# Splitting the late expert weights in the merge instead of in the recurrence, and running the recurrence's levels on the unmasked factor

## The chip, the cores and the metric

The kernel runs on one core of a Trainium2 chip. The metric is device microseconds of one launch, taken as the median of several runs. Engines are named as the profile names them: PE is TensorE (PEld its weight loads), DVE is VectorE, ACT is ScalarE, POOL is GpSimd, SP is SyncE, which here only issues DMA transfers.

## The reference

One inference step of one decoder layer, for a prompt of 1024 rows and 8 sample sequences of 8 rows, width 1024, everything in f32:

```python
def trunk_layer(x, p, x_prev, wkv0, ret0, pos0, ...):
    mix, wkv1, ret1 = hybrid_mixer(x, x_prev, wkv0, ret0, pos0, ...)  # one input projection, RWKV-7 heads, retention heads, W_out
    h = layer_norm(ALPHA * x + mix, ln1_g, ln1_b)
    ffn = hier_moe(h, ...)                                            # top group of 4, then 2 of its 4 experts
    h = layer_norm(ALPHA * h + ffn, ln2_g, ln2_b)
    ple = einsum(p, w_ple) * sigmoid(einsum(h, w_ple_gate))
    return h + rms_norm(ple, ple_norm_g), x[:, -1], wkv1, ret1

def step(S, inp):                                                     # rwkv7_scan, per row and head
    sa = einsum('bhvk,bhk->bhv', S, -kk_t)
    S = S * w_t[:, :, None, :] + sa[..., None] * (kk_t * a_t)[:, :, None, :] + v_t[..., None] * k_t[:, :, None, :]
    return S, einsum('bhvk,bhk->bhv', S, r_t)
```

The 16 experts have weights of 1024x512 and 256x1024 each.

## The kernel before, in words

**Stages.** The kernel goes through six stages with a barrier between them: `project` (the input projection, 0 to 321 us of the profile), `mixer` (the recurrence of both head groups, 324 to 878), `merge` (W_out, residual, layer norm and router logits, 878 to 1015), `route`, the experts, and `finish` (to 1512). The rows are in nine tiles of 128: tiles 0 to 7 are the prompt, tile 8 (NT) holds the 64 sample rows.

**Expert splits.** TensorE multiplies the large products in f16, with every f32 operand split in a high and a low f16 part: `split_hi` (L199, a scaled copy on ACT) and `split_lo` (L204, on DVE: operand minus high part). The expert weights don't depend on the rows, so they are split ahead of their use, in 96 chunks of 128x1024 f32 (512 KB), from the input `wx` into pairs in DRAM, `ws`, of the same size. 61 chunks go with the projection (POOL loads them at L338 and stores the pairs at L332, a ring of four; ACT `pair_hi_at` at L372, DVE `pair_lo_at` at L408, one chunk for each of the projection's 72 steps from step 8 on). The other 35 go with the mixer, five in each of tiles 0 to 6. There the raw chunk lies in s0T and the pair in r0, two places each, which are free until the sample tile; the ACT queue issues both transfers (`fetch` L1202, `put` L1208), ACT and DVE do the splits in `chunk` (L1227 and L1584).

**The recurrence.** A tile of 128 rows is treated at once: a triangular system, whose strictly lower factor L (per head two blocks of 64x64) is inverted by doubling. M and MT hold the inverse so far and its transpose. Level j takes blocks of size b = 2^j: for each of two groups g of four heads TensorE multiplies E (the part of L that couples neighbouring blocks of size b) by M (L878), ACT copies the product to X (L1156), TensorE forms the products of MT and X (L895, L899), and DVE adds the products into alternate blocks of M and MT (L1433, L1436). Levels 1 to 5 run so; a last level joins the two blocks of 64. E is ET, and POOL makes it for every level as L times a mask (`mask_e` L1683): ten per tile. POOL also starts MT as L times the mask of level 0 plus the identity (L1692, L1694), while DVE starts M by a predicated copy of the products in PSUM (`lowers` L1400). Everything else of a tile (shift mixing f_mix L1318, decay, norms of the tile before, retention) is spread between the levels: each engine works through its own list in order, and the lists were laid out by hand (`body`: PE L1063, ACT L1265, DVE L1609, POOL L1737). DVE, between levels 2 and 3, does f_bonus, chunk 0, f_mix of the next tile, chunk 1; between 4 and 5, f_z, chunks 2 and 3 and a gating; the fifth chunk is at the end. POOL's list is ET of level 1, start of MT, ET of level 2, norms (the powers L1716 and L1718), ET of levels 3 and 4, `scaled_b` (three operations of 128x512 on the previous tile, L1724 to L1728), `f_rn` (L1679), ET of level 5, `diagonal`, `tail`. The tiles run as tile 0, a loop over three pairs, tile 7, then the sample tile, which has only two levels.

**The merge.** For every tile t, POOL loads yT (the mixer's output, L1871) and x (L1875); ACT and DVE split yT; PE multiplies it with W_out in two halves (`mix` L1905, 48 matmuls a tile), turns the normalized rows (L1914) and forms the router's logits (L1921). DVE adds the residual half by half as products arrive (L1983), takes statistics (L1770 to L1775), normalizes (L1776, L1779), splits yT of tile t+2 (L204) and adds the logits' bias (L1974). POOL raises the variance to the power -1/2 (L1879) and only then issues the loads of tile t+2. ACT copies the rows (L1949), splits yT of tile t+2 (L199) and copies the turned rows (L1955). SP stores the rows (L1859).

Of the kernel before, what the change touches and what calls it, by code (L numbers as in the profile page):

```python
# [32 lines left out]
F16 = mybir.dt.float16  # L33
# [47 lines left out]
MC_EYE = MC_LVL + (LEVELS - 1) * HALF  # L81
# [19 lines left out]
TILE_CHUNKS = 5  # L101
EARLY_CHUNKS = CHUNKS - TILE_CHUNKS * (NT - 1)
C_READY, V2_READY, O_READY, PLACE_READY, COL_READY = 2, 16, 25, 56, 57


def shape_constants():
# [28 lines left out]
    for kind in range(2):  # L135
# [10 lines left out]
        for j in range(LEVELS - 1):  # L146
            b = 1 << j
            up = ok & (s // (2 * b) == t // (2 * b)) & (s // b % 2 == 0) & (t // b % 2 == 1)
            mc[kind, :, MC_LVL + j * HALF:MC_LVL + (j + 1) * HALF] = compact(up)
            if j == 0:  # L150
                mc[kind, :, MC_M0:MC_M0 + HALF] = compact(up.T)
# [289 lines left out]
class Arena:  # L441
# [4 lines left out]
             ("wlo", WA), ("wga", WA), ("mc", MC_N), ("mtu", HA * HALF))  # L446
# [42 lines left out]
def mixer(nc, const, arena, proj, fconst, s0T_d, r0_d, yT_d, wkv_p, ret_p, wkv_s, ret_s, w_out, wo_in, wx, ws):  # L489

    signals = []
    with ExitStack() as ctx:
# [51 lines left out]
        ET_all, M_all, MT_all, X_all = (sb(n, [P, HA, HALF]) for n in ("ET", "M", "MT", "X"))  # L544
        L, ET, M, MT, X = ([z[:, 4 * g:4 * g + 4] for g in range(2)] for z in (L_all, ET_all, M_all, MT_all, X_all))
# [19 lines left out]
        u_spread = [z[0:TS].rearrange("p a t -> p (a t)") for z in (X_all, ET_all, M_all)] + [z[0:TS] for z in (e1, e2)] + [spread[:, n] for n in range(3)]  # L565
        s0T = sb("s0T", [P, DB, 4, NA])
        r0 = sb("r0", [P, DB, 2, NV])
        raw = [s0T[:].rearrange("p b q d -> p (b q d)")[:, CHUNK * n:CHUNK * n + CHUNK] for n in range(2)]
        pair = [r0[:].rearrange("p b q d -> p (b q d)")[:, CHUNK * n:CHUNK * n + CHUNK].bitcast(F16).rearrange("p (h c) -> p h c", h=2) for n in range(2)]
# [31 lines left out]
        m0_d = sig("m0_d", 2)  # L601
# [87 lines left out]
        def _(sp):  # L689
# [31 lines left out]
            for n in range(2):  # L721
                sp.wait_ge(pair_out[n].sem, 16 * ((TILE_CHUNKS * (NT - 1) - n + 1) // 2))
# [24 lines left out]
        def _(pe):  # L747
# [350 lines left out]
        def _(act):  # L1098
# [100 lines left out]
            def fetch(t, u, m):  # L1199

                at = (u + m) % 2
                act.dma_start(raw[at], wx[EARLY_CHUNKS + TILE_CHUNKS * t + m]).then_inc(raw_in[at].sem, 16)  # L1202

            def put(t, u, m):

                act.wait_ge(pair_d.sem, pair_d.at(t, m + 1))
                at = (u + m) % 2
                act.dma_start(ws[EARLY_CHUNKS + TILE_CHUNKS * t + m], pair[at]).then_inc(pair_out[at].sem, 16)  # L1208

            def has_chunks(t):  # L1210
                return not (isinstance(t, int) and t == NT - 1)

            def renew(t, u):
                if later(t, 1):
                    put(t - 1, 1 - u, TILE_CHUNKS - 1)
                if has_chunks(t):
                    if later(t, 1):
                        fetch(t, u, 0)
                    fetch(t, u, 1)

            def swap(t, u, m):
                if has_chunks(t):
                    put(t, u, m)
                    if m + 2 < TILE_CHUNKS:
                        fetch(t, u, m + 2)

            def chunk(t, u, i, m):  # L1227

                if not has_chunks(t):
                    return  # L1230
                at, earlier = (u + m) % 2, TILE_CHUNKS * i + (TILE_CHUNKS * u + m) // 2
                if later(t, 1) or m >= 2:
                    act.wait_ge(pair_out[at].sem, 16 * earlier)
                act.wait_ge(raw_in[at].sem, 16 * (earlier + 1))
                split_hi(nc.scalar, pair[at][:, 0], raw[at], W_SCALE).then_inc(pair_a.sem, 1)

# [29 lines left out]
            def body(t, u, i):  # L1266
                turn(t)
                renew(t, u)
# [13 lines left out]
                chunk(t, u, i, 2)  # L1282
                chunk(t, u, i, 3)
# [27 lines left out]
        def _(dve):  # L1311
# [81 lines left out]
            def lowers(t, c):  # L1393
# [80 lines left out]
            def tail(t, u, c):  # L1474
# [12 lines left out]
                chunk(t, u, 4)  # L1487
# [121 lines left out]
            def body(t, u, i):  # L1609
# [1270 lines left out]
```

## Time and profile before

| | us |
|---|---|
| median of the three runs | 1511.89 |
| lowest and highest run | 1507.48, 1512.69 |
| the profiled execution | 1513.71 |
| its span | 1512.0 |
| busy: PE, DVE, ACT, POOL | 1302.4, 926.8, 470.3, 400.5 |

The profile covers one execution; its rows give starts in us from the start of the span. A bracket behind a row is the time for which the engine stood idle before the instruction and, behind the arrow, what it waited for last. Durations and waits below are of that execution; the three runs give the time that is to be predicted.

### The profile page before, as it was taken

How to read it: one execution, taken by the hardware profiler on the slowest of the kernel's cores; microseconds unless marked ns; L12 is line 12 of the kernel's file. 1: busy time of each engine (PE TensorE's matmuls, PEld its weight loads, DVE VectorE, ACT ScalarE, POOL GpSimd, SP SyncE). 2: the span in 40 equal slices, each digit the busy share in tenths (PEclk: the TensorE clock that was granted, in tenths of full speed). 3: DMA queues.
4: the chain of work that ended last, by engine and by line, in shares of the span. 5: the costliest groups of instructions: out<-in, count | busy, mean ns of one | idle time of the engine just before them, and what ended most of it. 6: DMA issues, size and time to landing. Idle time of an engine off the chain costs nothing. (4 is left out here: it accounts for less than half of the span.)

```text
span 1512.0 us, 31539 instructions
## 1 busy us (share of the span) xinstructions
PE 1302.4 (86%) x12172; PEld 818.2 (54%) x12173; DVE 926.8 (61%) x1544; ACT 470.3 (31%) x801; POOL 400.5 (26%) x436
## 2 busy tenths in 40 slices
PE   6999999958888887878987859972999999968987
PEld 3555566636776766666766525551555555524443
DVE  5456544437898798798895855544333343336775
ACT  3233333424443344334431122210233232312232
POOL 0022222213356256255352112201011111012321
PEclk9999999978988899899997569985999999987999
DMA  9899999982434535425320433329689895342431
GB/s 387 298 369 373 375 343 327 324 289 97 159 114 174 174 99 187 169 96 196 105 78 2 160 141 138 117 102 351 257 313 360 312 374 232 115 154 84 162 106 56
DMA packets 89581, 312.56 MB, mean 207 GB/s; under 512 B 8944, under 2 KB 25840, under 8 KB 87032
## 3 DMA queue, kind: packets, MB, share of 16 engines
q1 hardware_dynamic: 46104, 151.70, 26.9%
q0 software_dynamic: 28672, 105.66, 19.7%
q10 hardware_dynamic: 14688, 53.48, 9.8%
q8 instruction: 93, 1.52, 0.4%
q14 instruction: 24, 0.20, 0.0%
HBM read 203.59 MB, written 107.25 MB: 206 GB/s over the span
## 5 line engine op out<-in xcount | busy, mean ns | idle before, releaser
L321 PE MATMUL pj_ps<-pj_wh,pj_xh 128*128 128x448 f16 (+1 forms) x576 | 196.3, 341 | 14.6 <-DVE pj_wl L204 14.6
L321 PE MATMUL pj_ps<-pj_wl,pj_xh 128*128 128x448 f16 (+1 forms) x576 | 196.3, 341 | 0.0
L321 PE MATMUL pj_ps<-pj_wh,pj_xl 128*128 128x448 f16 (+1 forms) x576 | 196.3, 341 | 0.0
L2325 PE MATMUL ex_ps<-ex_w,ex_xh 128*128 x512 | 154.3, 383 | 2.6 <-issue 1.6
L204 DVE SCALAR_TENSOR_TENSOR pj_xT<-pj_xT 128x1024 f16<-128x1024 f32 x61 | 74.7, 1224 | 78.6 <-ACT pj_xT L199 78.6
L199 ACT ACTIVATE pj_xT<-pj_xT 128x1024 f16<-128x1024 f32 x61 | 64.3, 1054 | 135.7 <-DMA pj_xT<-in_wx 107.8
L1683 POOL TENSOR_TENSOR mx_ET<-mx_L,arena 128x256 f32<-128x256 f32 x80 | 80.0, 1020 | 95.9 <-ACT mx_L L1146 85.8
L878 PE MATMUL mx_ps<-mx_M,mx_ET 64*64 64x64 f32 x1344 | 61.9, 249 | 42.1 <-POOL mx_ET L1683 16.3
L2325 PE MATMUL ex_ps<-ex_w,ex_xl 128*128 x256 | 98.0, 383 | 0.0
L2431 DVE SCALAR_TENSOR_TENSOR ex_th<-ex_th,ex_ps 128x256 f32<-128x256 f32 x32 | 13.5, 421 | 131.6 <-ACT ex_th L2389 131.6
L2631 PE MATMUL fi_gate<-h_rows,fi_hh 128*128 128x512 f16 x288 | 89.3, 393 | 1.4 <-DVE fi_hl L204 1.4
L321 PEld LDWEIGHTS pj_ps<-pj_wh,pj_xh 128*128 128x128 f16 x576 | 56.6, 98 | 59.6 <-issue 15.1
L878 PEld LDWEIGHTS mx_ps<-mx_M,mx_ET 64*64 64x64 f32 x1344 | 54.9, 160 | 55.6 <-issue 54.2
L2325 PEld LDWEIGHTS ex_ps<-ex_w,ex_xh 128*128 128x128 f16 x512 | 50.5, 99 | 57.8 <-issue 5.5
L321 PEld LDWEIGHTS pj_ps<-pj_wl,pj_xh 128*128 128x128 f16 x576 | 56.6, 98 | 45.4 <-issue 0.9
L321 PEld LDWEIGHTS pj_ps<-pj_wh,pj_xl 128*128 128x128 f16 x576 | 56.6, 98 | 45.4 <-issue 0.9
L338 POOL DMA_DIRECT2D pj_xT<-in_wx x61 | 32.5, 533 | 178.5 <-DMA ws<-pj_xT 151.5
L2341 PE MATMUL ex_ps<-arena,ex_hidh 128*128 x256 | 76.1, 379 | 1.2 <-DVE ex_hidl L204 1.2
L428 DVE SCALAR_TENSOR_TENSOR arena<-pj_ps,pj_mus 128x448 f32<-128x448 f32 x72 | 41.6, 619 | 57.6 <-PE pj_ps L321 57.6
L895 PE MATMUL mx_ps<-mx_X,mx_MT 64*64 64x64 f32 x1312 | 63.9, 241 | 10.9 <-ACT mx_X L1156 10.6
L1905 PE MATMUL mg_ps<-mg_woh,mg_yh 128*128 128x512 f16 x144 | 55.3, 384 | 15.4 <-DVE mg_yl L204 15.4
L895 PEld LDWEIGHTS mx_ps<-mx_X,mx_MT 64*64 64x64 f32 x1312 | 54.8, 154 | 20.1 <-issue 20.0
(453 smaller groups left out, 2903.8 us busy)
## 6 DMA issues: line engine op xcount, KB each, us to landing
ex_w<-ws SPq DMA_DIRECT2D x16, 2048.0 KB, 10.5
pj_xT<-in_wx POOLq DMA_DIRECT2D x61, 512.0 KB, 6.3
ws<-pj_xT POOLq DMA_DIRECT2D x61, 512.0 KB, 6.8
mx_s0T<-in_wx ACTq DMA_DIRECT2D x35, 512.0 KB, 5.2
ws<-mx_r ACTq DMA_DIRECT2D x35, 512.0 KB, 4.2
arena<-ws SPq DMA_DIRECT2D x16, 1024.0 KB, 13.9
sorted_y<-ex_y ACTq DMA_DIRECT2D x32, 512.0 KB, 5.7
proj<-arena SPq DMA_DIRECT2D x72, 224.0 KB
```

The lines of the kernel that those rows point to most:

```text
L199: return act.activation(hi, x, ACT.Copy, scale=scale)
L204: return dve.scalar_tensor_tensor(lo, x, scale, hi, ALU.mult, ALU.subtract)
L321: mm = nc.tensor.matmul(bank[b][:, 0:width], x[:, m, k], packed(y, u, mixed)[:, k], start=(k == 0 and n == 0), stop=(k == KD - 1 and n == 2))
L338: pool.dma_start(raw[c % ring], wx[c]).then_inc(raw_in[c % ring], 16)
L428: nc.vector.scalar_tensor_tensor(stage[b][:, k], bank[b][:, 0:SLICE_M], 1.0 / W_SCALE, mus[:, k, s * SLICE_M:(s + 1) * SLICE_M], ALU.mult, ...
L878: m = mm(B[2 + g][c, h * HALF:(h + 1) * HALF], ET[g][c, h], M[g][c, h], start=True, stop=True)
L895: m = mm(B[4 + g][c, h * HALF:(h + 1) * HALF], MT[g][c, h], X[g][c, h], start=True, stop=True)
L1683: tt(ET[g][:], L[g][:], m, ALU.mult).then_inc(et_g.sem, 1)
L1905: m = nc.tensor.matmul(B[2 * u + half][:], x[u][:, k], w[:, k, 512 * half:512 * half + 512], start=(k == 0 and n == 0), stop=(k == KD - 1 ...
L2325: m = mm(B[u][:], a[u][:, k], w, start=(k == 0 and n == 0), stop=(k == KD - 1 and n == 2))
L2341: m = mm(B[5 + half][:], a[u][:, f], w, start=(f == 0 and n == 0), stop=(f == NF - 1 and n == 2))
L2631: m = nc.tensor.matmul(bank[:], x[:, k], w[:, k, cols], start=(k == 0 and n == 0), stop=(k == blocks - 1 and n == 2))
```

## The change

It has two parts. **The late chunks** move from the mixer to the merge. There are now four in each of the merge's tiles 0 to 7 (32), so that 64 are left for the projection. Raw chunks have two sets of four buffers, pairs one set of four. SP loads the raw chunks of tiles 0 and 1 ahead of its loop, then for each tile stores the rows, stores the four pairs (each after its low part) and loads the raw chunks of tile t+2. ACT makes the four high parts at the start of a tile, ahead of its wait for the normalized rows, DVE the four low parts at the end of its tile. `fetch`, `put`, `renew`, `swap` and `chunk` are gone from the mixer.

**The levels** use L itself in place of ET: what the product holds beside the coupling of neighbouring blocks is left behind, because M and MT now take over the product by predicated copies, under masks of the pairs of blocks, in place of the additions. The start of MT is a copy of the identity on POOL, at the end of the previous tile's list, and two predicated copies from L on DVE, behind those of M. ET, `mask_e` and POOL's `first` and `level` are gone; POOL's list for a tile is norms, `scaled_b`, `f_rn`, `diagonal`, `tail`, the identity.

```diff
-TILE_CHUNKS = 5
-EARLY_CHUNKS = CHUNKS - TILE_CHUNKS * (NT - 1)
+TILE_CHUNKS = 4
+EARLY_CHUNKS = CHUNKS - TILE_CHUNKS * NT
...
                 for g in range(2):
-                    pe.wait_ge(et_g.sem, et_g.at(t, n + g + 1))
                     if j == 1:
+                        pe.wait_ge(l_a.sem, l_a.at(t, g + 1))
                         pe.wait_ge(m0_d.sem, m0_d.at(t, g + 1))
                         pe.wait_ge(turn_a.sem, turn_a.at(t, 6))
...
-                            m = mm(B[2 + g][c, h * HALF:(h + 1) * HALF], ET[g][c, h], M[g][c, h], start=True, stop=True)
+                            m = mm(B[2 + g][c, h * HALF:(h + 1) * HALF], L[g][c, h], M[g][c, h], start=True, stop=True)
...
                     nc.vector.copy_predicated(M[g][:], m0, B[6 + g][:, 0:4 * HALF].rearrange("p (h t) -> p h t", t=HALF)).then_inc(m0_d.sem, 1)
+                up = c[:, MC_LVL:MC_LVL + HALF].bitcast(U32).unsqueeze(1).broadcast_to([P, 4, HALF])
+                dve.wait_ge(eye_g.sem, eye_g.at(t))
+                for g in range(2):
+                    dve.wait_ge(l_a.sem, l_a.at(t, g + 1))
+                    dve.nop(nofuse=True)
+                    nc.vector.copy_predicated(MT[g][:], up, L[g][:]).then_inc(m0_d.sem, 1)
...
                     if j < last:
                         dve.wait_ge(m_p.sem, m_p.at(t, n))
-                        x = half(M[g].rearrange("p h t -> p (h t)"), 0)
-                        tt(x, half(B[4 + g][:, 0:4 * HALF], 0), x, ALU.add).then_inc(m_d.sem, 1)
+                        dve.nop(nofuse=True)
+                        nc.vector.copy_predicated(half(M[g], 0), own(MC_MM), product(B[4 + g], 0)).then_inc(m_d.sem, 1)
                     dve.wait_ge(mt_p.sem, mt_p.at(t, n))
-                    x = half(MT[g].rearrange("p h t -> p (h t)"), 1)
-                    tt(x, half(B[6 + g][:, 0:4 * HALF], 1), x, ALU.add).then_inc(mt_d.sem, 1)
+                    dve.nop(nofuse=True)
+                    nc.vector.copy_predicated(half(MT[g], 1), own(MC_MT), product(B[6 + g], 1)).then_inc(mt_d.sem, 1)
...
+            def eye(t):
+                if later(t, 1):
+                    pool.wait_ge(mt_p.sem, mt_p.at(t - 1))
+                pool.nop(nofuse=True)
+                nc.gpsimd.tensor_copy(MT_all[:], eye_c.unsqueeze(1).broadcast_to([P, HA, HALF])).then_inc(eye_g.sem, 1)
...
             def body(t, u, i):
-                first(t, mc)
-                level(t, 2, mc)
                 if later(t, 1):
                     norms(t - 1)
-                level(t, 3, mc)
-                level(t, 4, mc)
-                if later(t, 1):
                     scaled_b(t - 1)
                 f_rn(t + 1)
-                level(t, 5, mc)
                 diagonal(t)
                 tail(t, u)
+                eye(t + 1)
...
-                with sp.Fori(0, NT) as t:
-                    store(t, 0)
+                def fetch(t, u):
+                    for m in range(TILE_CHUNKS):
+                        sp.dma_start(raw[u][m][:], wx[EARLY_CHUNKS + TILE_CHUNKS * t + m]).then_inc(raw_in[u].sem, 16)
+
+                def put(t):
+                    for m in range(TILE_CHUNKS):
+                        sp.wait_ge(pair_lo.sem, pair_lo.at(t, m + 1))
+                        sp.dma_start(ws[EARLY_CHUNKS + TILE_CHUNKS * t + m], pair[m][:]).then_inc(pair_out[m].sem, 16)
...
+                for u in range(2):
+                    fetch(u, u)
+                with sp.Fori(0, NT // 2 - 1) as i:
+                    for u in range(2):
+                        store(2 * i + u, u)
+                        put(2 * i + u)
+                        fetch(2 * i + u + 2, u)
...
+                def chunks(t, u, i):
+                    act.wait_ge(raw_in[u].sem, raw_in[u].at(i))
+                    for m in range(TILE_CHUNKS):
+                        act.wait_ge(pair_out[m].sem, pair_out[m].at(t, 0))
+                        split_hi(nc.scalar, pair[m][:, 0], raw[u][m][:], W_SCALE).then_inc(pair_hi.sem, 1)
+
                 def tile(t, u, i, ahead):
+                    if not (isinstance(t, int) and t == NT):
+                        chunks(t, u, i)
                     act.wait_ge(h_d.sem, h_d.at(t))
...
+                def chunks(t, u):
+                    for m in range(TILE_CHUNKS):
+                        dve.wait_ge(pair_hi.sem, pair_hi.at(t, m + 1))
+                        split_lo(nc.vector, pair[m][:, 1], raw[u][m][:], W_SCALE, pair[m][:, 0]).then_inc(pair_lo.sem, 1)
...
                     if isinstance(t, int) and t == NT:
                         logits_of(NT)
+                    else:
+                        chunks(t, u)
```

## Rows read from the trace of the kernel before

**Rows 1.** Windows by stage: length, busy by engine, clock, DMA share, GB/s.

```profile
60.00:310.00 250.00, 250.00 (x1436) 140.32 (x1435) 130.71 (x153) 86.33 (x98) 61.75 (x117) 1.00 0.98 349
324.00:878.00 554.00, 448.07 (x7690) 362.73 (x7690) 453.00 (x825) 195.53 (x399) 231.21 (x202) 0.86 0.39 136
965.92:1004.73 38.81, 38.03 (x216) 21.97 (x215) 19.04 (x33) 8.47 (x11) 6.79 (x7) 1.00 0.24 88
```

**Rows 2.** Groups by line, recurrence: operation, count, busy us, mean ns, idle before.

```profile
L1683 POOL TENSOR_TENSOR mx_ET<-mx_L,arena 128x256 f32<-128x256 f32 x80 | 80.0, 1020 | 95.9 <-ACT mx_L L1146 85.8 <-PE mx_ps L878 10.1
L878 PE MATMUL mx_ps<-mx_M,mx_ET 64*64 64x64 f32 x1344 | 61.9, 249 | 42.1 <-POOL mx_ET L1683 16.3 <-DVE mx_M L1433 14.4 <-issue 9.9
L204 DVE SCALAR_TENSOR_TENSOR mx_r<-mx_s0T,mx_r 128x1024 f16<-128x1024 f32 x35 | 47.9, 1385 | 0.0
L1433 DVE TENSOR_TENSOR mx_M<-mx_ps,mx_M 128x128 f32<-128x128 f32 x82 | 23.1, 281 | 2.3 <-PE mx_ps L895 2.2
```

**Rows 3.** Windows, tile 4 of the recurrence (a tile with splits).

```profile
532.00:540.61 8.61, 5.10 (x110) 5.01 (x112) 8.54 (x12) 1.45 (x5) 8.24 (x6) 0.80 0.37 124
540.61:548.57 7.96, 4.65 (x103) 3.51 (x101) 7.13 (x14) 3.45 (x6) 7.56 (x6) 0.98 0.39 134
548.57:553.43 4.86, 4.86 (x96) 4.31 (x92) 4.86 (x10) 1.79 (x4) 0.00 (x0) 0.69 0.01 3
553.43:573.66 20.23, 19.78 (x327) 16.22 (x327) 19.45 (x33) 10.50 (x20) 5.10 (x5) 1.00 0.32 105
```

**Rows 4.** Windows, tile 7 of the recurrence (no splits).

```profile
757.54:764.48 6.94, 4.81 (x111) 4.84 (x113) 5.57 (x9) 1.20 (x4) 6.29 (x7) 0.75 0.77 305
764.48:772.48 8.00, 4.90 (x108) 3.56 (x105) 7.17 (x14) 1.44 (x4) 7.25 (x5) 1.00 0.01 2
772.48:775.63 3.15, 3.06 (x91) 2.87 (x87) 2.80 (x8) 1.79 (x4) 0.00 (x0) 1.00 0.02 5
```

**Rows 5.** Timeline of PE, tile 0 and sample tile: start, us, instruction, idle.

```profile
369.06 0.68 PE L895 MATMUL mx_ps<-mx_X,mx_MT 64*64 64x64 f32 x16 [3.12 <-ACT mx_X L1156]
...
807.26 4.99 PE L1014 MATMUL mx_ps<-mx_arT,mx_s0T 64*64 64x16 f32 x90 [4.62 <-DVE mx_G L1405]
```

**Rows 6.** Timeline of DVE, mixer start and tile 4 to 5.

```profile
332.13 2.03 DVE L1318 TENSOR_TENSOR mx_sh<-mx_sh,mx_past 128x1792 f32<-128x1792 f32 x1 [6.90 <-DMA mx_past<-proj]
...
534.05 1.71 DVE L204 SCALAR_TENSOR_TENSOR mx_r<-mx_s0T,mx_r 128x1024 f16<-128x1024 f32 x1
535.68 2.54 DVE L1318 TENSOR_TENSOR mx_sh<-mx_sh,mx_past 128x1792 f32<-128x1792 f32 x1
...
573.66 0.77 DVE L1400 COPY_PREDICATED mx_M<-arena,mx_ps 128x256 f32<-128x256 uint32 x2
576.06 1.49 DVE L1405 TENSOR_TENSOR mx_G<-mx_ps,arena 128x384 f32<-128x384 f32 x3 [1.62 <-PE mx_ps L854]
```

**Rows 7.** Timeline of DVE, merge.

```profile
888.95 4.62 DVE L204 SCALAR_TENSOR_TENSOR mg_wol<-arena,mg_woh 128x1024 f16<-128x1024 f32 x4
...
972.61 1.23 DVE L204 SCALAR_TENSOR_TENSOR mg_yl<-mg_yT,mg_yh 128x1024 f16<-128x1024 f32 x1 [3.60 <-ACT mg_yh L199]
...
976.57 0.69 DVE L1983 SCALAR_TENSOR_TENSOR mg_h<-mg_x,mg_ps 128x512 f32<-128x512 f32 x1 [2.05 <-PE mg_ps L1905]
```

**Rows 8.** Timeline of POOL and ACT, merge: its start and one period.

```profile
878.92 0.64 POOL L1871 DMA_DIRECT2D mg_yT<-yT_d  x1 [0.43 <-POOL halves L1867]
...
886.72 1.06 ACT L199 ACTIVATE mg_yh<-mg_yT 128x1024 f16<-128x1024 f32 x1 [6.25 <-DMA mg_yT<-yT_d]
...
967.65 0.57 POOL L1871 DMA_DIRECT2D mg_yT<-yT_d  x1
...
971.52 1.06 ACT L199 ACTIVATE mg_yh<-mg_yT 128x1024 f16<-128x1024 f32 x1 [1.34 <-DMA mg_yT<-yT_d]
```

**Rows 9.** DMA issues, whole run: count, KB each, median us to landing.

```profile
pj_xT<-in_wx POOLq DMA_DIRECT2D x61, 512.0 KB, 6.3
ws<-pj_xT POOLq DMA_DIRECT2D x61, 512.0 KB, 6.8
```

More of the change, by code:

```diff
@@ L80 @@
 MC_LVL = MC_M0 + HALF
[L81 removed]
+MC_MM = MC_LVL + HALF
+MC_MT = MC_MM + HALF // 2
+MC_EYE = MC_MT + HALF // 2
 MC_CDEC = MC_EYE + HALF
@@ L144, in compact @@
             return np.concatenate([x[:HALF, :HALF], x[HALF:, HALF:]], 0)
-        for j in range(LEVELS - 1):
+        up = ok & (s // 2 == t // 2) & (s % 2 == 0) & (t % 2 == 1)
+        mc[kind, :, MC_LVL:MC_LVL + HALF] = compact(up)
+        mc[kind, :, MC_M0:MC_M0 + HALF] = compact(up.T)
+        valid = (np.arange(P) < (P if kind == 0 else TS))[:, None]
+        row = np.arange(P)[:, None] % HALF
+        for j in range(1, LEVELS - 1):
             b = 1 << j
[L148 to L151, printed above, removed]
+            pairs = HALF // (2 * b)
+            own = valid & (row // (2 * b) == np.arange(pairs)[None, :])
+            mc[kind, :, MC_MM + pair_at(j):MC_MM + pair_at(j) + pairs] = own & (row // b % 2 == 1)
+            mc[kind, :, MC_MT + pair_at(j):MC_MT + pair_at(j) + pairs] = own & (row // b % 2 == 0)
         mc[kind, :, MC_EYE:MC_EYE + HALF] = compact(s == t)
@@ L564, in mixer @@
         rv_spread = [past[0:TS, 512 * n:512 * n + 512] for n in range(3)] + [z[0:TS] for z in (kk, kp, t3, ga, e3)]
-        u_spread = [z[0:TS].rearrange("p a t -> p (a t)") for z in (X_all, ET_all, M_all)] + [z[0:TS] for z in (e1, e2)] + [spread[:, n] for n in range(3)]
+        u_spread = [z[0:TS].rearrange("p a t -> p (a t)") for z in (X_all, L_all, M_all)] + [z[0:TS] for z in (e1, e2)] + [spread[:, n] for n in range(3)]
         s0T = sb("s0T", [P, DB, 4, NA])
         r0 = sb("r0", [P, DB, 2, NV])
-        raw = [s0T[:].rearrange("p b q d -> p (b q d)")[:, CHUNK * n:CHUNK * n + CHUNK] for n in range(2)]
-        pair = [r0[:].rearrange("p b q d -> p (b q d)")[:, CHUNK * n:CHUNK * n + CHUNK].bitcast(F16).rearrange("p (h c) -> p h c", h=2) for n in range(2)]
         wTs = sb("wTs", [64, 2, 4, 2, TS])
@@ L1422, in level, with product, own @@
             def level(t, j, c, last=LEVELS - 1):
+                b, pairs = 1 << j, HALF >> (j + 1)
                 def half(x, side):
-                    return x.rearrange("p (n two b) -> p n two b", two=2, b=1 << j)[:, :, side]
+                    return x.rearrange("p h (n two b) -> p h n two b", two=2, b=b)[:, :, :, side]
+                def product(bank, side):
+                    return half(bank[:, 0:4 * HALF].rearrange("p (h t) -> p h t", t=HALF), side)
+                def own(at):
+                    at += pair_at(j)
+                    return c[:, at:at + pairs].bitcast(U32).unsqueeze(1).unsqueeze(3).broadcast_to([P, 4, pairs, b])
                 for g in range(2):
@@ L1808, in merge @@
         stats, mv, rs = sb("stats", [P, 12]), sb("mv", [P, 4]), sb("rs", [P, 1])
+        raw = [[sb(f"raw{u}{m}", [P, CHUNK]) for m in range(TILE_CHUNKS)] for u in range(2)]
+        pair = [half_precision(f"pair{m}", [P, 2, CHUNK]) for m in range(TILE_CHUNKS)]
         B = [ctx.enter_context(nc.psum_tensor(f"mg_ps{b}", [P, 512], F32)) for b in range(8)]
@@ L1815, in merge @@
         x_in = [Signal(nc, soft, f"mg_x_in{u}", 1, 16) for u in range(2)]
+        raw_in = [sig(f"raw_in{u}", TILE_CHUNKS, 16) for u in range(2)]
+        pair_out = [sig(f"pair_out{m}", 1, 16, primed=True) for m in range(TILE_CHUNKS)]
+        pair_hi, pair_lo = sig("pair_hi", TILE_CHUNKS), sig("pair_lo", TILE_CHUNKS)
         wo_hi, wo_lo = sig("wo_hi", 1), sig("wo_lo", 1)
```

107 lines of the change are left out of this document (21 added, 86 removed).

## The prediction

> **What bounds the kernel now.** First the windows by stage [rows 1]: in the projection TensorE is busy for all of its 250 us, beside a DMA share of 0.98; in the recurrence VectorE is the busiest engine, 453 of 554 us, with TensorE at 448; in the merge TensorE is busy for 38.03 of 38.81 us, three tiles of 12.93, with VectorE at 19.04 and a DMA share of 0.24. So splits leave a stage that VectorE fills and enter one that has room on VectorE and DMA. Next, what the changed parts cost in the recurrence, from the groups by line [rows 2]: 35 splits take 47.9 us on VectorE, the additions to M 23.1 (0.281 each); GpSimd spends 80.0 us masking the factor, and TensorE's level matmul (L878) stood 16.3 us for that and 14.4 us for VectorE's M.
>
> Then one steady tile with splits (tile 4), cut at the ends of its level additions [rows 3]: level 2 to 3 is 8.61 us, 3 to 4 is 7.96, 4 to 5 is 4.86, and VectorE is busy for 20.53 of the sum, 21.43. TensorE's waits for M come from the order on VectorE, which does splits and the next tile's elementwise work first. Tile 7 has no splits [rows 4]: 6.94, 8.00 and 3.15, together 18.09. What follows level 5 in tile 4 lasts 20.23 us with TensorE busy for 19.78 [rows 3], so the split there (the fifth) is hidden and its removal gains nothing.
>
> **The recurrence.** Level 2 to 3: 8.61 less two splits at 1.71 [rows 6] is 5.2; tile 7 comes near it with 5.57 us of VectorE's work, its other 1.37 us being idle behind TensorE's wait for the mask. Level 3 to 4 has no split: 8.00 in tile 7, of which VectorE is busy for 7.17, partly stretched beside GpSimd's masks; I take 6.9, with 8.0 as the other end. Level 4 to 5: tile 7 shows 3.15; I take 3.4, because a dependent chain of matmul, copy, matmul now sets it. Sum 15.5. **A tile with splits gains 5.9, six of them 35.4; tile 7 gains 18.09 − 15.5 = 2.6.** Tile 0 has no earlier tile's work, and there TensorE stood 3.12 us for X, whose copy waited for a split [rows 5]: I take 3. The sample tile loses GpSimd's start of MT, beside which VectorE's spreads run ahead of a 4.62 us wait of TensorE [rows 5]: 2 (0 to 4.6). The first raw load no longer stands before tile 0's own loads: 0.7 (0 to 3, of the 6.90 us wait in [rows 6]). Together 43.7.
>
> What is added: 20 level additions per tile become predicated copies, each behind a no-op. The one predicated pair of before takes 0.77 for two of 128x256, with no idle mark for its no-op [rows 6], so nothing in it says that one of 128x128 takes longer than an addition: 0 to 0.1 us more each, 0 to 2 us a tile, about a third of it on the path. Two more predicated copies start MT in each tile; they lie in VectorE's wait for the first gram products (1.62 us in tile 4 [rows 6]), and without that cover cost 0.8 a tile. GpSimd's one copy of the identity replaces four operations and runs at the previous tile's end. I take off 3. **Mixer: −41**, from −32 (level 3 to 4 stays at 8.0, predicated copies at their dearest) to −46.
>
> A rule weighed here. GpSimd's three scaling operations of the previous tile stood behind level 4's masks; now they follow the norms at once, beside the bonus and the shift mixing of L1318. That operation took 2.54 us beside GpSimd in tile 4 and 2.03 for tile 0, ahead of the first tile [rows 6]. I keep 2.5 for it and gain nothing there. The Trainium skill ("SBUF — State Buffer", on the shared port pair) says that an operation of VectorE with two SBUF inputs and one of GpSimd that reads SBUF block each other for the whole instruction. By that rule the move only shifts the collisions; without it 0.5 us more per tile would be gained, 4 in all, inside the range.
>
> **The projection.** Three more chunks enter (64 for 61), starting three steps earlier and ending at the same step. VectorE is busy 131 of 250 us there and TensorE covers it [rows 1]: 0. DMA is the risk, at a share of 0.98: 3 MB more at 349 GB/s are 9 us of transfers in the earliest steps; −1 to +4.
>
> **The merge.** Now VectorE's chain. Of 12.93 us it waits 2.05 for the second half of the products [rows 7]; 10.9 are its own chain, including 3.60 us for the split of the coming yT, which is loaded only after GpSimd's power of this tile. Four splits join the end of the chain: four in a row take 4.62 [rows 7]. 10.9 + 4.6 = **15.5 us, more than TensorE's 12.93: the stage changes its bound.** The first period, where VectorE's chain has no such wait to fill, gets 4.6 too.
>
> The yT load is the second term. It was issued at 967.65 and used at 971.52, 3.9 us later [rows 8], beside a DMA share of 0.24. Now each tile moves eleven blocks of 512 KB (four raw, four pairs, yT, x, h rows), 5.8 MB, for three: at the projection's 349 GB/s 16.5 us, nearly the whole period. SP queues four stores and then four loads behind the splits, some 12 us of bytes; GpSimd issues yT 4.7 us after the last split (967.65, less the end of the split a period earlier, 960.9, less the wait of 2.05), with about 3.8 us of the loads left. Bounds of its delay: 0; 2.4, as the same load of 512 KB takes in the projection (6.3 median [rows 9]); 3.9, as yT's first load took at the merge's start beside SP's loads (878.92 to 886.72, 7.8 us [rows 8]). Queues that share equally would cost yT its own size again, 512 KB at 349 GB/s: 1.5. I take that, below the projection's 2.4, because there stores stand in the same queue. The period is then 17.0, just above what the bytes need. The Trainium skill ("DMA: Bandwidth & Descriptors", "Queues, rings and completion order") says that each DMA engine goes round its queues packet by packet; by that rule the delay is the 1.5, without it the merge's start would be the nearer measure, with 3.9 and a period of 19.4.
>
> Six periods at 17.0 − 12.93 are 24.4; with 4.6 for the first and −2 for the last (no yT ahead of it) **the merge loses 27** (18 at a period of 15.5, 41 at 19.4). Its start has 4 MB more to load: +0.5 (0 to 3). On ScalarE the four splits (a hi split takes 1.06 [rows 8]) now stand ahead of the row copy and the yT split, and wait for the last tile's stores: landing in 6.8 as in the projection [rows 9], they leave it free about 8 us after VectorE's last split, before yT can have landed (4.7 + 5.4); stores 3 us later than that would delay every tile. TensorE idles some 4 us per tile, which the longer period covers even if its clock falls for a while. Route, experts and finish stay.
>
> **Sum.** 1513.7 (the profiled execution; span 1512.0) − 41 + 27 + 0.5 = 1500.2; less the 1.8 by which that execution stands above the runs' median of 1511.9: **1498.5**.
>
> **Rivals.** (1) VectorE's chain without a late yT: a period of 15.5, merge +18, so 1490. For it: the loads could be done before yT is issued. Against: 16.5 us of bytes. Chance 0.17. (2) Slower: yT queues behind the raw loads and the stores land late, so that the load takes 7.8 us or more in each tile. Break-even is a period of (41 − 2.6)/6 + 12.93 = 19.3, the price of the merge's start; at 20.5, with a mixer gain of 36, the sum is 1513.7 − 36 + 48 + 0.5 − 1.8 = 1524. For it: [rows 8], and a byte budget that is full. Against: at the merge's start x and a second tile stood in the same queue. Chance 0.13. (3) The masks go but the waits don't: M's copies still stand behind the bonus and L1318, TensorE waits for VectorE where it waited for GpSimd, level 3 to 4 keeps 8.0 and the copies cost their most: mixer −32, merge +27, 1508. For it: in tile 4 VectorE was busy 8.54 of 8.61. Against: 3.4 of that were splits. Chance 0.17.
>
> **How the numbers follow.** The forecast, 1490 to 1508, has 0.53. A measurement of this kernel can tell about 0.5%, 7.6 us, from no change: faster is below 1504.3, slower above 1519.5. Faster: most of the forecast (0.42) and (1), together 0.59; same: the rest of the forecast (0.11), (3) and 0.02 of (2), 0.30; slower: 0.11 of (2). The range, 1484 to 1516, takes in (1), (3), the projection's slip and the part of (2) that ends near no change, and leaves about 0.1 at either end.
>
> **What would show it.** Right: no wait of TensorE on GpSimd in the levels; level 2 to 5 in 15.5 us; a period of 16 to 18 in the merge, with VectorE waiting little for products, its split of yT waiting 4 to 6 us, TensorE idle about 4 us, a DMA share near 0.9; the projection's end where it was. Wrong: a merge period still at 13 or near 20; TensorE waiting for M as long as before; a longer projection.

## The result, and the profile after

The changed kernel takes 1523.35 us (median of 6 runs, 1521.35 to 1527.8) against 1512.29 before (6 runs): a ratio of 1.0078, interval 1.0057 to 1.0099. It is slower, by 11 us, where 1498.5 was forecast, and outside the range. The profiled execution took 1527.8 us with a span of 1525.9, 13.9 more than the span before; it is the slowest of the six.

The windows of the changed kernel by stage and for single stretches (length; busy time of PE, PEld, DVE, ACT, POOL with counts; clock; DMA share; GB/s). The first two are stages; the next four are tile 4, which starts at 558.17, cut as in [rows 3]; then come a stretch of the sample tile, a period of the merge, and three stretches of 3 to 4 us.

```profile
60.00:310.00 250.00, 250.00 (x1437) 140.40 (x1435) 129.23 (x151) 86.35 (x98) 60.75 (x115) 1.00 0.98 349
324.00:851.00 527.00, 440.52 (x7690) 353.82 (x7690) 413.06 (x808) 160.44 (x364) 141.21 (x93) 0.86 0.21 73
571.15:576.06 4.91, 3.49 (x103) 3.10 (x101) 4.84 (x10) 1.20 (x4) 4.83 (x3) 1.00 0.02 3
576.06:582.86 6.80, 4.73 (x109) 3.54 (x106) 5.97 (x14) 1.44 (x4) 4.19 (x3) 1.00 0.01 2
582.86:586.13 3.27, 3.18 (x92) 2.92 (x89) 2.90 (x9) 1.79 (x4) 0.00 (x0) 1.00 0.02 5
586.13:615.11 28.98, 21.14 (x327) 17.09 (x326) 18.68 (x32) 9.43 (x19) 7.08 (x5) 0.88 0.32 117
805.00:822.00 17.00, 16.35 (x86) 10.66 (x87) 11.30 (x21) 3.48 (x6) 2.30 (x2) 0.50 0.11 41
912.83:932.58 19.75, 14.64 (x71) 7.45 (x70) 11.17 (x16) 7.28 (x9) 2.59 (x3) 0.83 0.81 293
500.00:503.00 3.00, 0.00 (x0) 0.00 (x0) 0.00 (x0) 0.00 (x0) 0.00 (x0) 0.50 1.01 419
720.00:724.00 4.00, 1.96 (x40) 1.42 (x36) 2.05 (x6) 0.00 (x0) 0.00 (x0) 1.00 1.01 231
924.00:928.00 4.00, 2.79 (x7) 1.04 (x8) 4.00 (x5) 0.85 (x2) 0.00 (x0) 0.50 0.17 71
```

The projection is what it was. The three stretches of the levels sum to 14.98 us, where [rows 3] had 21.43. But the stretch behind the last level of this tile lasts 28.98, and a merge period 19.75 for 12.93.

The 28.98 is not to be set against the 20.23 of [rows 3]. Counted from 0, the tile of [rows 3], which starts at 518.13, is tile 3. The loop takes tiles 1 and 2, 3 and 4, 5 and 6 in turn, so its program jumps back behind tiles 2 and 4. In the kernel before, the stretch behind level 5 took 26.4 us in tile 2 and 26.2 in tile 4, and 20.1 in tiles 1, 3, 5 and 6. So tile 4 lost 2.7 us there.

Where the 13.9 us of span come from, with the mixer cut at the first copies that start M of each tile, and the merge at its first split and at the operation on the variance (L1711) of each tile:

| stretch | before | after | gain | forecast |
|---|---|---|---|---|
| up to tile 0's M | 351.23 | 352.05 | −0.8 | 0.7 |
| tile 0 | 50.20 | 46.76 | 3.4 | 3, less copies |
| tiles 1 to 6 | 343.27 | 315.16 | 28.1 | 35.4, less copies (3 in all) |
| tile 7 | 59.91 | 62.26 | −2.4 | 2.6 |
| sample tile up to the merge | 74.95 | 76.28 | −1.3 | 2 |
| merge, first split to first variance | 24.28 | 25.11 | −0.8 | −0.5 |
| merge, eight periods | 100.89 | 142.17 | −41.3 | −27 |
| the rest | 507.27 | 506.11 | 1.2 | 0 |

The mixer gained 27 of the 41 us forecast, and the merge lost 41 instead of 27. Both halves of the sum are short by 14.

**The merge's ring.** Four timelines of the changed kernel follow (start, us, instruction, idle before it and its releaser): DVE, ACT, POOL and SP's queue, around one period.

```profile
904.18 1.23 DVE L215 SCALAR_TENSOR_TENSOR mg_yl<-mg_yT,mg_yh 128x1024 f16<-128x1024 f32 x1 [7.98 <-ACT mg_yh L210]
...
905.41 4.62 DVE L215 SCALAR_TENSOR_TENSOR mg_pair<-mg_raw,mg_pair 128x1024 f16<-128x1024 f32 x4
...
923.92 1.23 DVE L215 SCALAR_TENSOR_TENSOR mg_yl<-mg_yT,mg_yh 128x1024 f16<-128x1024 f32 x1 [8.01 <-ACT mg_yh L210]
```
```profile
922.84 1.06 ACT L210 ACTIVATE mg_yh<-mg_yT 128x1024 f16<-128x1024 f32 x1 [5.75 <-DMA mg_yT<-yT_d]
```
```profile
914.55 0.57 POOL L1833 DMA_DIRECT2D mg_yT<-yT_d  x1
```
```profile
906.80 3.73 SPq L1808 DMA_DIRECT2D ws<-mg_pair  x4
910.75 2.61 SPq L1803 DMA_DIRECT2D mg_raw<-in_wx  x4
917.28 0.36 SPq L1800 DMA_DIRECT2D h_dram<-h_rows  x1
926.55 3.74 SPq L1808 DMA_DIRECT2D ws<-mg_pair  x4
```

POOL issues yT at 914.55 and ACT can use it at 922.84, 8.3 us later; [rows 8] had 3.9 in a period of before and 7.8 at the merge's start. Its issue falls 3.8 us after that of the first of four raw loads. VectorE stands 8 us for it, then does yT's low part and only then the four low parts (925.16 on), which the stores wait for, which the next raw loads stand behind. So transfers and VectorE's work alternate: from 924 to 928 the DMA share is 0.17, while the period's is 0.81. Seven blocks of 512 KB are issued from 910.75 on (four raw, yT, x, h rows), 3.67 MB, and ACT could use yT 12.1 us after 910.75. The window of these 12.1 us:

```profile
910.75:922.84 12.09, 9.35 (x56) 5.59 (x54) 4.59 (x8) 4.22 (x5) 2.59 (x3) 0.98 1.01 351
```

DMA was full all that time (share 1.01) and moved 351 GB/s, 4.2 MB, part of it the stores still under way. So yT landed near the end of the seven blocks: in the median of the run a raw load lands 6.5 us after its issue, yT 8.0 and x, which is issued behind yT, 9.3.

**The mixer's lost gain.** PE and SP's queue at the turn of the loop (behind tile 2, where the program jumps back) and in tile 7, changed kernel:

```profile
498.13 0.65 PE L792 MATMUL mx_ps<-mx_ident,mx_e 128*128 128x128 f32 x4 [3.75 <-issue]
...
504.31 1.01 PE L792 MATMUL mx_ps<-mx_ident,mx_e 128*128 128x128 f32 x4 [5.01 <-issue]
...
725.71 0.48 PE L901 MATMUL mx_ps<-mx_MT,mx_X 64*64 64x64 f32 x4 [3.72 <-issue]
```
```profile
497.01 0.33 SPq L708 DMA_DIRECT2D mx_sh<-proj  x1
...
498.56 0.53 SPq L711 DMA_DIRECT2D mx_fc<-in_fconst  x1
...
715.90 0.43 SPq L725 DMA_DIRECT2D mx_s0T<-in_s0T  x1
716.37 0.43 SPq L726 DMA_DIRECT2D mx_r<-in_r  x1
```

The same turn in the kernel before:

```profile
511.89 1.11 PE L790 MATMUL mx_ps<-mx_ident,mx_e 128*128 128x128 f32 x4 [3.38 <-issue]
515.07 1.01 PE L790 MATMUL mx_ps<-mx_ident,mx_e 128*128 128x128 f32 x4 [1.22 <-ACT mx_bT L1142]
```
```profile
512.27 0.34 SPq L704 DMA_DIRECT2D mx_sh<-proj  x1
```

TensorE stands twice with "issue" as the releaser, 3.75 and 5.01 us, waiting for nothing that the profile shows. In the second, from 500 to 503 no engine works and the DMA share is 1.01: SP's loads of the coming tile are running. Before, the same two places had 3.38 us with "issue" (511.89) and 1.22 behind ACT (515.07), and SP's loads were issued from 512.27 to 514.76. In tile 7, 3.72 us more stand inside a level, where from 720 to 724 the share is again 1.01.

### The profile page after: what moved, and what is told of

The parts are those of the page before. It is cut to its first block and busy times, and to the rows that moved or that the text cites. A ratio compares the mean times of both kernels' runs of the same rounds, so it can differ in the third digit from the quotient of the medians.

```text
span 1525.9 us, 31481 instructions
## 1 busy us (share of the span) xinstructions
PE 1306.4 (86%) x12172; PEld 811.6 (53%) x12173; DVE 925.8 (61%) x1562; ACT 471.0 (31%) x801; POOL 313.2 (21%) x331
## 5 line engine op out<-in xcount | busy, mean ns | idle before, releaser
L215 DVE SCALAR_TENSOR_TENSOR pj_xT<-pj_xT 128x1024 f16<-128x1024 f32 x64 | 78.3, 1224 | 86.7 <-ACT pj_xT L210 86.7
L210 ACT ACTIVATE pj_xT<-pj_xT 128x1024 f16<-128x1024 f32 x64 | 67.5, 1054 | 144.0 <-DMA pj_xT<-in_wx 117.3
L1867 PE MATMUL mg_ps<-mg_woh,mg_yh 128*128 128x512 f16 x144 | 61.5, 427 | 41.9 <-DVE mg_yl L215 41.9
L2408 DVE SCALAR_TENSOR_TENSOR ex_th<-ex_th,ex_ps 128x256 f32<-128x256 f32 x32 | 13.5, 421 | 131.8 <-ACT ex_th L2366 131.8
L880 PE MATMUL mx_ps<-mx_M,mx_L 64*64 64x64 f32 x1344 | 55.0, 232 | 22.6 <-DVE mx_M L1402 19.5
L1158 ACT COPY mx_X<-mx_ps 128x256 f32<-128x256 f32 x84 | 30.3, 371 | 131.1 <-PE mx_ps L880 128.8
L880 PEld LDWEIGHTS mx_ps<-mx_M,mx_L 64*64 64x64 f32 x1344 | 48.3, 145 | 37.1 <-issue 36.1
L901 PE MATMUL mx_ps<-mx_MT,mx_X 64*64 64x64 f32 x1344 | 60.6, 232 | 3.7 <-issue 3.7
```

The costliest lines, as they stand in the source:

```text
L210: return act.activation(hi, x, ACT.Copy, scale=scale)
L215: return dve.scalar_tensor_tensor(lo, x, scale, hi, ALU.mult, ALU.subtract)
L880: m = mm(B[2 + g][c, h * HALF:(h + 1) * HALF], L[g][c, h], M[g][c, h], start=True, stop=True)
L901: m = mm(B[6 + g][c, h * HALF:(h + 1) * HALF], X[g][c, h], MT[g][c, h], start=True, stop=True)
L1867: m = nc.tensor.matmul(B[2 * u + half][:], x[u][:, k], w[:, k, 512 * half:512 * half + 512], start=(k == 0 and n == 0), stop=(k == KD - 1 ...
```

## The experiments

The kernels were timed beside runs of the kernel before on the same chip (median 1514.97 for the first four, 1513.26 for the other three).

**1. The levels alone.** The chunks stay where they were (cut, against the kernel before).

```diff
 EARLY_CHUNKS = CHUNKS - TILE_CHUNKS * (NT - 1)
...
-                            m = mm(B[2 + g][c, h * HALF:(h + 1) * HALF], ET[g][c, h], M[g][c, h], start=True, stop=True)
+                            m = mm(B[2 + g][c, h * HALF:(h + 1) * HALF], L[g][c, h], M[g][c, h], start=True, stop=True)
```

> The levels' part alone, splits as before. If the two parts add up: the 16.3 us in which TensorE stood for GpSimd's masks go, VectorE still does the splits, so level 2 to 3 stays near 8.2 us and 4 to 5 near 4.9 in a tile with splits, level 3 to 4 falls from 8.0 to 6.9; tile 7 falls from 18.1 to 15; the sample tile gains 2.5: about 14 us less than before, 1498. Rival: what the mixer gained came from the splits leaving alone, and with them in place VectorE hides every gain: 1509 to 1512, tile 7 and the sample tile alone faster.

Measured: 1505.92, ratio 0.9947 (0.993 to 0.9965). The merge's periods are the old ones. In the recurrence level 3 to 4 falls from 7.97 to 6.5 us, but level 2 to 3 grows from 8.6 to 9.2 or 9.4. That stretch of one tile (its window, one line of DVE's timeline and one of POOL's):

```profile
585.54:594.75 9.21, 4.66 (x90) 4.01 (x90) 9.14 (x11) 3.20 (x6) 5.24 (x4) 0.73 0.34 120
```
```profile
589.74 3.08 DVE L1328 TENSOR_TENSOR arena<-arena,mx_past 128x1792 f32<-128x1792 f32 x1
```
```profile
588.81 2.12 POOL L1739 TENSOR_TENSOR mx_y<-mx_y,mx_vec 128x512 f32<-128x512 f32 x1
```

The unmasked factor is a gain by itself, 8 us by the ratio, though not the 14 expected: level 2 to 3 was to fall to about 8.2. With the splits still in the tile the shift mixing takes 3.08 us, for 2.54 in [rows 6] and 2.14 or 2.37 in the whole change.

**2. The chunks alone.** The masked factor stays, and the additions (cut, against the kernel before).

```diff
-TILE_CHUNKS = 5
+TILE_CHUNKS = 4
...
                             m = mm(B[2 + g][c, h * HALF:(h + 1) * HALF], ET[g][c, h], M[g][c, h], start=True, stop=True)
```

> The move of the splits alone, levels by masks and additions as before. If the parts add up: tiles 1 to 6 look like tile 7 of before, 18.1 us from level 2 to 5 for 21.4, 20 us in all and 3 in tile 0, less 6 to 11 us of longer stalls of TensorE without a releaser; the merge loses 41 as after the whole change: 1535 to 1540. Rival: the masks were hidden by the splits' end and come to nothing without them, so that the levels' part has no worth of its own: 1523 as after the change.

Measured: 1530.64, ratio 1.0106 (1.0078 to 1.0134). Most tiles take the levels of [rows 4]: 6.9, 8.0 and 3.15. The merge's periods are 17.3 to 19.3 in the middle, 134.6 in all (+33.7, where 41 were expected). By the ratios the parts give −8 and +16, sum +8; the whole measured +11.8. So the moved chunks carry the loss; the 4 us between the sum and the whole lie inside the intervals and show nothing.

**3. SP's loads later in the mixer.** In the loop the loads for a tile wait until L of the tile before it has been copied (`l_a`), that is, for TensorE's first blocks there; the sample's state loads wait for levels 3 and 5 of tile 7.

```diff
+                    sp.wait_ge(l_a.sem, l_a.at(2 * i + u + 1, 2))
                     load(2 * i + u + 2, u, i + 1)
...
+            sp.wait_ge(mt_d.sem, mt_d.at(NT - 1, 6))
             sp.dma_start(s0T[:], s0T_d).then_inc(s0T_in.sem, 16)
+            sp.wait_ge(mt_d.sem, mt_d.at(NT - 1, 10))
             sp.dma_start(r0[:], r0_d).then_inc(s0T_in.sem, 16)
```

> After, with SP's loads of the next tile in the loop held until the current tile's factor has been copied, and the sample states' loads held until levels 3 and 5 of tile 7. Theory: TensorE's stalls with no releaser at the loop's back edge (3.4 and 4.3 to 5.0) and in tile 7 (3.7) are its program being loaded behind SP's transfers; with these out of the way the second stall at each back edge falls to under 2 and that of tile 7 goes: 8 to 11 us less than after, 1512 to 1515. Rival: the stalls belong to the branch and to the code itself: 1523, stalls where they were; or the loads come too late for the shift mixing and each tile waits for them: over 1530.

Measured: 1510.86, ratio 0.9988 (0.9967 to 1.0009), 12.5 us below the change. The same turn of the loop: PE, then SP's queue, then the windows.

```profile
494.96 0.65 PE L795 MATMUL mx_ps<-mx_ident,mx_e 128*128 128x128 f32 x4 [3.96 <-issue]
...
498.13 1.01 PE L795 MATMUL mx_ps<-mx_ident,mx_e 128*128 128x128 f32 x4 [1.67 <-issue]
```
```profile
501.31 0.34 SPq L708 DMA_DIRECT2D mx_sh<-proj  x1
```
```profile
497.00:501.00 4.00, 2.87 (x69) 2.42 (x68) 0.00 (x0) 1.32 (x4) 0.00 (x0) 0.50 0.01 4
...
789.00:805.00 16.00, 14.07 (x140) 9.45 (x140) 15.69 (x26) 3.38 (x6) 4.39 (x3) 1.00 0.32 109
```

The first stall stays (3.96), the second falls from 5.01 to 1.67 with the DMA share at 0.01. The stretch behind level 5 is 27.28 and 26.63 us in the two tiles where the change had 30.08 and 28.89 (before: 26.4 and 26.2), and tile 7 takes 54.38 for 62.26. From the first tile to the sample 13.5 us are gained, of them 7.9 in tile 7. The sample tile gains another 5.4: 16 us of it ran at a granted clock of 1.00, where 17 us at the same place of the change ran at 0.50. (These are of the profiled execution, at 1502.31 the fastest of ten and 8.6 us below their median; not all of them need be in the median.) The merge's periods sum to 138.7, nearly as slow as in the change (142.2). So the loads do lengthen the stalls, and that cost is apart from the merge's.

One stall got longer here, and it fits: in the sample tile the transfers that SP issued from 797 to 805 (state outputs and W_out) still run while TensorE stands with "issue". PE's line of the change, then that of this run with the window of the stall's first 3.6 us:

```profile
839.39 1.08 PE L1053 MATMUL mx_ps<-mx_ident,mx_y 128*128 128x128 f32 x4 [2.37 <-issue]
```
```profile
817.64 1.09 PE L1056 MATMUL mx_ps<-mx_ident,mx_y 128*128 128x128 f32 x4 [5.23 <-issue]
```
```profile
812.40:816.00 3.60, 0.01 (x1) 0.00 (x0) 3.50 (x7) 0.00 (x0) 1.15 (x1) 0.50 1.00 391
```

The stall of 2.37 stood beside a DMA share of 0.14; the one of 5.23 began beside a share of 1.00.

**4. Raw loads behind the next tile's rows, ahead of its stores.** SP's order becomes rows of t+1, raw loads for t+2, stores of t+1.

```diff
-                        store(2 * i + u, u)
-                        put(2 * i + u)
-                        fetch(2 * i + u + 2, u)
+                        store(2 * i + u + 1, 1 - u)
+                        fetch(2 * i + u + 2, u)
+                        put(2 * i + u + 1)
```

> After, with SP's four raw loads for tile t+1 issued after the rows of tile t are stored, that is after GpSimd has issued the load of yT. Theory that yT lands late because the raw loads stand ahead of it: yT lands in 4 to 5.5 us for 8.0, the period falls from 19.4 to 16 or 17, six of them make 15 to 20 us less than after, 1504 to 1508. Rival, the bytes: 5.8 MB per tile at 300 GB/s are 19 us in whatever order, the period stays at 19 and the wait moves from yT to the raw chunks: 1520 to 1525.

Measured: 1510.22, ratio 0.9982 (0.9961 to 1.0003); periods 15.4 to 18.6, sum 130.85. ACT's timeline and its groups in the merge:

```profile
921.56 1.06 ACT L210 ACTIVATE mg_pair<-mg_raw 128x1024 f16<-128x1024 f32 x1 [10.35 <-DMA ws<-mg_pair]
```
```profile
L210 ACT ACTIVATE mg_pair<-mg_raw 128x1024 f16<-128x1024 f32 x32 | 33.4, 1055 | 66.8 <-DMA ws<-mg_pair 64.2 <-DMA mg_raw<-in_wx 2.1
```

yT lands in a median of 6.2 us for 8.0, but the stores, now behind the raw loads in one queue, land in 7.7 for 3.0. ScalarE waits 64.2 us for them, and its splits stand ahead of the row copy and yT's split. The wait moved from one transfer to another; 11 us of the merge came back, for 15 to 20 expected.

**5. No raw loads for tiles 2 to 7.**

```diff
                         put(2 * i + u)
-                        fetch(2 * i + u + 2, u)
...
-                    act.wait_ge(raw_in[u].sem, raw_in[u].at(i))
+                    act.wait_ge(raw_in[u].sem, raw_in[u].at(0))
```

> After, without the raw loads of tiles 2 to 7 in the merge (the splits work on the chunks of tiles 0 and 1 again, so the late experts' weights are not the model's); splits, stores and everything else stay. Theory, yT waits behind the raw loads: yT lands in 4 to 5 us for 8.0 and the period falls to VectorE's own 11.6 with the wait for yT of 4 to 5, 15.5 to 16.5; the merge is 20 to 25 us shorter. Rival, the splits themselves or their stores (ScalarE's wait of 4.4 for the pairs) hold the period: 18 to 19.5 as after.

Measured, one run: 1501.1. DVE, ACT and POOL in one period:

```profile
926.12 1.23 DVE L215 SCALAR_TENSOR_TENSOR mg_yl<-mg_yT,mg_yh 128x1024 f16<-128x1024 f32 x1 [3.74 <-ACT mg_yh L210]
```
```profile
925.03 1.06 ACT L210 ACTIVATE mg_yh<-mg_yT 128x1024 f16<-128x1024 f32 x1 [1.48 <-DMA mg_yT<-yT_d]
```
```profile
921.03 0.57 POOL L1832 DMA_DIRECT2D mg_yT<-yT_d  x1
```

yT takes 4.0 us, VectorE waits 3.74 (3.60 in [rows 7]), and the middle periods are 15.5 to 15.9 with one of 17.1. That is VectorE's chain of the prediction, 15.5. All of the 4 us by which the change's periods exceed it go with the raw loads. (This run takes away their bytes as well as their place ahead of yT; experiment 7 shows that the bytes by themselves fit into 14 us.)

**6. The low parts ahead of yT.** On VectorE the four low parts of a tile move ahead of the split of the coming yT and of the logits.

```diff
+                    if not (isinstance(t, int) and t == NT):
+                        chunks(t, u)
                     if ahead:
                         split(t + 2, u)
...
-                    else:
-                        chunks(t, u)
```

> After, with VectorE's four low parts moved in front of the split of the coming yT, into the wait for its load. Theory, the period is a ring in which yT's load, VectorE's low parts, their stores and the raw loads follow one another and the queues stand idle while VectorE works: with the stores begun during yT's load the ring is cut, the wait of 8 us shrinks to 1 to 3 us and the period to 14.5 to 16: merge 22 to 30 us shorter, 1495 to 1503 on a chip where after is 1526. Rival, the bytes: 5.8 MB at the 300 GB/s of after are 19 us, the period stays and yT's wait is put down to another transfer: 1520 to 1526.

Measured: 1493.64, ratio 0.988 (0.9844 to 0.9916). DVE's timeline, and the DMA view's landing times (count, KB each, median us):

```profile
904.83 4.62 DVE L215 SCALAR_TENSOR_TENSOR mg_pair<-mg_raw,mg_pair 128x1024 f16<-128x1024 f32 x4
911.71 1.23 DVE L215 SCALAR_TENSOR_TENSOR mg_yl<-mg_yT,mg_yh 128x1024 f16<-128x1024 f32 x1 [2.26 <-ACT mg_yh L210]
```
```profile
mg_raw<-in_wx SPq DMA_DIRECT2D x32, 512.0 KB, 10.2
ws<-mg_pair SPq DMA_DIRECT2D x32, 512.0 KB, 8.2
...
mg_yT<-yT_d POOLq DMA_DIRECT2D x9, 512.0 KB, 7.4
```

yT is hardly sooner (7.4), raw loads and stores are slower, and yet the middle periods are 13.8 to 15.0, sum 109.4: the 4.62 us now lie inside the wait for yT, of which 2.26 are left. So it was the order on VectorE, a wait in front of work that did not need it, that let yT's landing set the period. The mixer keeps its stalls here.

**7. Both orders: 3 and 6 together.**

> Both edits, VectorE's low parts ahead of the split of yT and SP's loads in the mixer held as in sp_late. If the two losses are independent the gains add up, 12 us in the mixer and 22 to 30 in the merge: 1480 to 1492, under both kernels. If the merge's queues are full anyhow: 1510, as sp_late alone.

Measured: 1479.79, ratio 0.9794 (0.9749 to 0.984), the best of all, 2.1% below the kernel before and, by the two ratios, 2.8% below the change. By the medians, experiment 3 gave 12.5 us and experiment 6 29.7; both orders together give 43.6, so the two gains add up. Two middle periods of the merge:

```profile
898.02:912.27 14.25, 13.12 (x74) 7.34 (x73) 11.17 (x16) 7.25 (x9) 2.59 (x3) 1.00 1.02 413
912.27:926.24 13.97, 13.11 (x74) 7.33 (x73) 11.17 (x16) 7.33 (x9) 2.59 (x3) 1.00 1.03 419
```

The DMA share is 1.02 to 1.03 through the period: 5.8 MB at 413 GB/s are 14.0 us, so by this share what bounds the merge now is the bytes, with TensorE (13.1) just below.

## Why the prediction was wrong

**The levels: right.** Level 2 to 5 took 14.98 to 16.53 us in tiles 1 to 6, mean 15.7, for 15.5 forecast, and the six gained 34.2 of 35.4. By stretch: 4.9 to 6.0 for 5.2, 6.8 for 6.9, 3.3 to 4.8 for 3.4. The waits on GpSimd's mask are gone; the waits for M grew by a third of that (19.5 us for 14.4 [rows 2]), so rival (3) falls. The groups of PE, then of DVE, in the recurrence:

```profile
L880 PE MATMUL mx_ps<-mx_M,mx_L 64*64 64x64 f32 x1344 | 55.0, 232 | 22.6 <-DVE mx_M L1402 19.5 <-issue 1.7 <-ACT mx_wTs L1178 1.3
```
```profile
L1405 DVE COPY_PREDICATED mx_MT<-arena,mx_ps 128x128 f32<-128x128 uint32 x80 | 26.2, 328 | 7.6 <-PE mx_ps L901 7.5
L1402 DVE COPY_PREDICATED mx_M<-arena,mx_ps 128x128 f32<-128x128 uint32 x80 | 25.5, 319 | 5.1 <-PE mx_ps L897 4.5 <-issue 0.5
```

A predicated copy takes 0.32 us for the 0.28 of an addition [rows 2], inside the 0 to 0.1 that was bounded.

**The shared port: the caution cost little.** The shift mixing was priced at 2.5 us because GpSimd's scaling now runs beside it. Behind the first two it took 2.14 us four times and 2.37 three times, against 2.03 alone [rows 6], so 0.2 to 0.4 of the 0.5 us a tile that the prediction gave up were gained. DVE and POOL in tile 4 of the change:

```profile
573.20 2.14 DVE L1272 TENSOR_TENSOR arena<-arena,mx_past 128x1792 f32<-128x1792 f32 x1
```
```profile
573.54 2.93 POOL L1668 TENSOR_TENSOR mx_y<-mx_y,mx_vec 128x512 f32<-128x512 f32 x1
```

VectorE started first here, and GpSimd's scaling took 2.93 us; the like one after it, at 576.55, took 1.73. In experiment 1 GpSimd started first (588.81), and VectorE's mixing took 3.08. The Trainium skill ("SBUF — State Buffer", "SBUF: two separate sides") says that whichever of the two starts first has the shared port for the whole instruction and the other is blocked. These two orders agree with it; the prediction kept VectorE's price without asking which would start first.

**"Tile 7 gains 2.6": wrong, by a consequence left out.** The prediction removed ScalarE's and VectorE's splits from the mixer, but of the transfers it counted only that the first raw load no longer stands before tile 0's own loads. It did not ask what SP would then do sooner. SP's wait for the last pair store, which had held the sample's state loads to 756.41, went too; they now leave at 715.90, on top of the sample's rows, and TensorE's stall of 3.72 us follows. The kernel of experiment 2, without that wait, has such a stall too (3.26); that of experiment 1, which keeps the wait, has none at this place, only one of 1.6 some levels later. Up to the end of level 2, tile 7 took 18.91 us for 12.92; it gained only 1.1 in levels 2 to 5 and 2.5 behind them. At the turns of the loop the tiles' loads fall into the stall that was always there. The price is 6.4 us in the stretches behind level 5 of tiles 2 and 4, and in tile 7 five less than forecast; experiment 3 gives 12.5 us back by moving SP's loads alone. Rows for it were in reach: the prediction read the stretch behind level 5 in one tile without a turn (20.23 us) and held that for all tiles, while tiles 2 and 4 had 26.4 and 26.2 there, with a stall of 3.4 in each.

That the stall at the turn is the engine's own program being loaded is an inference: it stands where the loop jumps back and "issue" is its only mark, and the DMA view has four packets of the instruction queues among the 564 between 496 and 506. The Trainium skill ("Runtime: NRT & Kernel Launch", "Instruction fetch mechanics") says that a taken branch to a place not yet loaded forces such a load by DMA before execution goes on, and that a block's boundary passed in order is mostly hidden. The first agrees with 3.38 to 3.96 us at the turn behind tile 2 in the kernels before, after, 3 and 7. For the second, 3.72 us in tile 7 at a share of 1.01, outside any turn, speak against "hidden" beside a full DMA, if that stall is such a boundary, which no view shows.

**"The sample tile 2": wrong, and the cause stays open.** It lost 1.3 us. With the levels alone, where the state loads were still held, it lost 0.7 (75.64 for 74.95), so those loads are not the whole reason.

**The merge: the mechanism right, the size of one term wrong.** VectorE's chain of 15.5 is what experiment 5 measured. The step that failed is "Queues that share equally would cost yT its own size again, 512 KB at 349 GB/s: 1.5. I take that". Measured, yT came 4.4 us later than before in the period shown (8.3 for 3.9). Going round the queues packet by packet (the Trainium skill, "DMA: Bandwidth & Descriptors", "Queues, rings and completion order") gave the prediction the 1.5, and no run here bears that size out. The row of the merge's start [rows 8], with its 3.9, was the near measure, and with it the prediction itself had worked out a period of 19.4 and a loss of 41: measured are 18.0 to 20.2, mean 19.4, and 41.3. (The first period's 4.8 and the last one's −2.4 were forecast as 4.6 and −2.) The reason given against it, that x and a second tile stood in the same queue, did not hold. So this half went by rival (2), given 0.13, whose break-even of 19.3 was met. Experiment 5 bears out that yT waits behind the raw loads; late stores, the rival's other half, were not seen in the change (they land in 3.0 us), only in experiment 4. That the rival's 1524 lies near the measured 1523.35 is luck: it had 36 for the mixer and 48 for the merge, where 27 and 41 were measured. (The prediction's sums are up to 0.6 high, 1498.5 for 1498.4 and 1508 for 1507.4, which changes nothing.)

**Second order.** The prediction treated the period as a chain plus a delay. It is a ring: yT, low parts, stores, raw loads, yT. Hence DMA idles (0.17 for 4 us) in a stage that was thought nearly bound by bytes, and the bandwidth went up to 419 GB/s once the ring was cut, above the 349 at which the prediction counted the bytes.

## What to carry to other kernels

When work moves into a stage, put it on its engine ahead of the wait for a transfer that it doesn't need, or that wait is paid in full; a landing time is priced by the nearest row with the same mix of transfers, not by an ideal sharing. When work leaves a stage, follow every queue that had waited for it: what it now issues sooner may fall on a stall. An "issue" wait at a loop's turn is worth a look at what DMA does in those microseconds.

## What was not expected of the hardware

- A stall of TensorE without a releaser lasts 1.7 us at a DMA share of 0.01 and 5.0 at 1.01, at the same place of the program; one of 3.7 appears in tile 7 that isn't there when the state loads are held; and in the sample tile one of 2.4 at 0.14 became 5.2 when transfers at 1.00 fell on it.
- In the sample tile the granted clock was 0.50 for 17 us in the change and 1.00 for 16 us in experiment 3 and 0.99 in 7, at the same place (1.2 and 2.4 GHz); the sample tile was 5.4 us shorter there. What tips the clock there wasn't settled: TensorE had been busy for 24.55 of 28.77 us before it in the one and 23.64 of 29.10 in the other.
- DMA moved 413 to 419 GB/s over whole merge periods (loads and stores together), where the projection moved 349 at a share of 0.98.
